# A fourth seven-product pair per gate/up block, with two of its weight sums made in HBM

## The edit

A fourth k pair (6, beside 4, 5 and 7) becomes mixed in every gate/up block, and the order of units changes with it. For all four pairs, two of the four weight sums are now made over the whole width of 5632 columns before the first gate/up block and kept in an HBM tensor `forms` (4 x 2 x 128 x 5632 float32): GpSimd issues a DMA that copies a row tile of `w_up` to both places, and two accumulating DMAs that add a row tile of `w_gate` to one and the second row tile of `w_up` to the other. This is done in 16 parts of 1408 columns, one step every seven units from unit 8 on; each step issues a copy, the adds of the part before, and tells SyncE of the part before that. In the gate/up blocks an up unit of a mixed pair takes one half from `w_up` and one from `forms`, and the other formed sum is loaded into `t3_raw` one unit later. VectorE makes only the other two sums there. Signs of the activation sums change to suit, in the down projection and the last gate too, where VectorE still makes four sums. TensorE now takes the third sum's product last in each mixed pair. The transposes of the activations use banks 2 and 3 instead of 0 and 1.

```diff
+MIXED = (4, 5, 6, 7)
 PLAIN = [g for g in range(UPB) if g not in MIXED]
-SEQ = ([("gate", g) for g in PLAIN[:4]] + [("gate", MIXED[0]), ("up", MIXED[0])] + [("gate", g) for g in PLAIN[4:]]
-       + [("gate", MIXED[1]), ("up", MIXED[1])] + [("up", PLAIN[0])]
-       + [("gate", MIXED[2]), ("up", MIXED[2])] + [("up", g) for g in PLAIN[1:]])
-assert len(SEQ) == 2 * UPB
-FIRST_SEQ = [("gate", g) for g in PLAIN]
-for n, m in enumerate(MIXED):
-    FIRST_SEQ += [("gate", m), ("up", m)] + [("up", g) for g in (PLAIN[n:n + 1] if n < len(MIXED) - 1 else PLAIN[n:])]
-assert len(FIRST_SEQ) == 2 * UPB
+
+
+def gate_up_order(first):
+
+    gates, ups = [("gate", g) for g in PLAIN], [("up", g) for g in PLAIN]
+    pairs = [[("gate", m), ("up", m)] for m in MIXED]
+    if first:
+        seq = gates + pairs[0] + ups[:1] + pairs[1] + ups[1:2] + pairs[2] + pairs[3] + ups[2:]
+    else:
+        seq = gates[:3] + pairs[0] + gates[3:] + pairs[1] + ups[:1] + pairs[2] + ups[1:2] + pairs[3] + ups[2:]
+    assert len(seq) == 2 * UPB
+    return seq
+
+
+FIRST_SEQ, SEQ = gate_up_order(True), gate_up_order(False)
+TURN_BEHIND = 2
 
 
...
+FORM_COLS = FF_A * CB * 11 // 24
+FORM_PARTS = [(lo, q) for lo in range(0, (FF_A + FF_B) * CB, FORM_COLS) for q in range(len(MIXED))]
+FORM_STEP, FORM_START = 7, 8
...
+        forms = nc.dram_tensor("forms", (len(MIXED), 2, P, (FF_A + FF_B) * CB), F32, kind="Internal").ap()
...
-                def gate_up(i, seq):
+                def gate_up(i, seq, follows):
 
                     for j, (side, g) in enumerate(seq):
-                        w = w_gate if side == "gate" else w_up
+                        w, col = w_gate if side == "gate" else w_up, i * CB + at * CB
+                        to = raw[j % RING]
+                        formed_one = side == "up" and g in MIXED
                         if j >= RING and seq[j - RING] in [("gate", m) for m in MIXED]:
                             sp.wait_ge(t4_ready, i * len(MIXED) + (mg + MIXED.index(seq[j - RING][1]) + 1))
-                            fetch(j, w, KU * g, i * CB + at * CB)
+                        elif follows and j < RING and SEQ[j - RING] in [("gate", m) for m in MIXED]:
+                            sp.wait_ge(t4_ready, i * len(MIXED) + (mg + MIXED.index(SEQ[j - RING][1]) + 1 - len(MIXED)))
                         else:
-                            load(i * (2 * UPB) + (u0 + j), j, w, KU * g, i * CB + at * CB)
-
-                gate_up(0, SEQ if at else FIRST_SEQ)
+                            sp.wait_ge(lo_ready, i * (2 * UPB) + (u0 + j - (RING - 1)))
+                        if formed_one:
+                            sp.dma_start(to[:, 1, :], w[:, KU * g + 1, bass.ds(col, CB)]).then_inc(raw_landed[j % RING], 16)
+                            sp.dma_start(to[:, 0, :], forms[MIXED.index(g), 0, :, bass.ds(col, CB)]).then_inc(
+                                form_landed[MIXED.index(g)], 16)
+                        else:
+                            fetch(j, w, KU * g, col)
+                        if j and seq[j - 1] in [("up", m) for m in MIXED]:
+                            q = MIXED.index(seq[j - 1][1])
+                            if not isinstance(i, int) or mg + i + q:
+                                sp.wait_ge(t3_lo_ready, i * len(MIXED) + (mg + q))
+                            sp.dma_start(t3_raw[:], forms[q, 1, :, bass.ds(col, CB)]).then_inc(t3_landed, 16)
+
+
+                if not at:
+                    sp.wait_ge(formed, len(FORM_PARTS))
+                gate_up(0, SEQ if at else FIRST_SEQ, False)
                 with sp.Fori(1, n) as i:
-                    gate_up(i, SEQ)
+                    gate_up(i, SEQ, True)
...
-            pool.wait_ge(g_ready, 1)
-            for u in range(U_QKV, U_WO + 1):
-                for k in range(2):
-                    for s in AT[u][k]:
-                        post(*s)
-            for i in range(2):
-                pool.wait_ge(h_sum, i + 1)
-                rstd(h_rs[i][:], h_ms[i][:], h_s[i][:], 1.0 / D, EPS, h_rstd, i)
+            def copy_form(n):
+
+                lo, q = FORM_PARTS[n]
+                cs = slice(lo, lo + FORM_COLS)
+                second = w_up[:, KU * MIXED[q], cs]
+                g.dma_start(forms[q, :, :, cs],
+                            second.unsqueeze(0).to_broadcast([2, P, FORM_COLS])).then_inc(form_copied, 16)
+
+            def add_form(n):
+
+                lo, q = FORM_PARTS[n]
+                cs = slice(lo, lo + FORM_COLS)
+                pool.wait_ge(form_copied, 16 * (n + 1))
+                g.dma_start(forms[q, 0, :, cs], w_gate[:, KU * MIXED[q], cs], accum_op=ALU.add).then_inc(form_added, 16)
+                g.dma_start(forms[q, 1, :, cs], w_up[:, KU * MIXED[q] + 1, cs], accum_op=ALU.add).then_inc(form_added, 16)
+
+            def tell_form(n):
+
+                pool.wait_ge(form_added, 32 * (n + 1))
+                g.memset(told[:, n:n + 1], 0.0).then_inc(formed, 1)
+
+            for u in range(U_QKV, U_PP):
+                if u == U_QKV + 3 * UPB:
+                    pool.wait_ge(g_ready, 1)
+                if u <= U_WO:
+                    for k in range(2):
+                        for s in AT[u][k]:
+                            post(*s)
+                n, off = divmod(u - FORM_START, FORM_STEP)
+                if not off:
+                    pool.wait_ge(lo_ready, u)
+                    for lag, make in ((2, tell_form), (1, add_form), (0, copy_form)):
+                        if 0 <= n - lag < len(FORM_PARTS):
+                            make(n - lag)
+                if u == U_GUA + UPB:
+                    pool.wait_ge(h_sum, 1)
+                    rstd(h_rs[0][:], h_ms[0][:], h_s[0][:], 1.0 / D, EPS, h_rstd, 0)
+            pool.wait_ge(h_sum, 2)
+            rstd(h_rs[1][:], h_ms[1][:], h_s[1][:], 1.0 / D, EPS, h_rstd, 1)
...
-            def mixed_units(u, j, q, n):
+            def mixed_units(u, j, q, n, turned=None):
 
                 first, last = q == 0, q == len(MIXED) - 1
...
                 product(pair[1][1][:], xT_hi[:, k0, a1], xT_lo[:, k0, a1], uh[:, 0, :], ul[:, 0, :], first, False)
                 product(pair[1][0][:], F_hi[:, q, 1, :], F_lo[:, q, 1, :], uh[:, 1, :], ul[:, 1, :], first,
                         False).then_inc(unit_used, 1)
-                pe.wait_ge(t3_lo_ready, n)
-                product(bg[2][:], F_hi[:, q, 2, :], F_lo[:, q, 2, :], t_hi[:, 2, :], t_lo[:, 2, :], first, last)
                 pe.wait_ge(t24_lo_ready, n)
                 product(bg[1][:], F_hi[:, q, 0, :], F_lo[:, q, 0, :], t_hi[:, 0, :], t_lo[:, 0, :], first, last)
-                product(pair[0][1][:], xT_hi[:, k1, a1], xT_lo[:, k1, a1], t_hi[:, 1, :], t_lo[:, 1, :], False,
+                product(pair[0][1][:], xT_hi[:, k1, a1], xT_lo[:, k1, a1], t_hi[:, 1, :], t_lo[:, 1, :], False, last)
+                pe.wait_ge(t3_lo_ready, n)
+                if turned is not None:
+                    for f in range(2):
+                        pe.wait_ge(ff_free[f], turned)
+                product(bg[2][:], F_hi[:, q, 2, :], F_lo[:, q, 2, :], t_hi[:, 2, :], t_lo[:, 2, :], first,
...
-            def split_mixed(u, j, n, n0_first, between=None):
-
-                act.wait_ge(t1_ready, n)
+            def split_mixed(u, j, n, ready, between=None):
+
+                ready()
                 act.wait_ge(unit_used, u - (RING - 1))
                 f(w_hi[j % RING][:], raw[j % RING][:], ACT.Copy).then_inc(hi_ready, 1)
-                if not n0_first:
-                    act.wait_ge(t_used, n - 1)
-                f(t_hi[:, 2, :], t3_raw[:], ACT.Copy).then_inc(t3_hi_ready, 1)
                 if between:
                     between()
+                if not isinstance(n, int) or n > 1:
+                    act.wait_ge(t_used, n - 1)
                 act.wait_ge(t4_ready, n)
                 f(t_hi[:, 0:2, :], t24_raw[:], ACT.Copy).then_inc(t24_hi_ready, 1)
+
+            def third(n, ready):
+
+                ready()
+                f(t_hi[:, 2, :], t3_raw[:], ACT.Copy).then_inc(t3_hi_ready, 1)
+
+            def split_formed(u, j, n, q, blocks, between=None):
+
+                def first_landed():
+                    act.wait_ge(raw_landed[j % RING], (u - j % RING) * (16 // RING) + 16)
+                    act.wait_ge(form_landed[q], blocks * 16)
+
+                split_mixed(u, j, n, first_landed, between)
+                third(n, lambda: act.wait_ge(t3_landed, blocks * (16 * len(MIXED)) + 16 * (q + 1 - len(MIXED))))
+
...
-            def split_mixed(u, j, n, first, between):
+            def split_sums(u, j, n, between=None):
 
                 jg, ju = (j - 1) % RING, j % RING
-                if first:
-                    wait_read(dve, ("hA", UPB - 2))
-                dve.wait_ge(lo_ready, u)
-                dve.wait_ge(raw_landed[ju], (u - ju) * (16 // RING) + 16)
-                v.tensor_tensor(t3_raw[:], raw[ju][:, 1, :], raw[ju][:, 0, :], ALU.subtract).then_inc(t3_ready, 1)
```

(71 more changed lines are left out.)

50 lines of the change are left out of this document (27 added, 23 removed).

## The program it belongs to

```python
h = h + concat(gated_deltanet, moba_attention) @ w_o     # both from xn @ w_in
hn = rms_norm(h, ffn_norm)
h = h + (silu(hn @ w_gate) * (hn @ w_up)) @ w_down       # w_gate, w_up: 2048 x 5632
gate = sigmoid(rms_norm(h, ple_norm) @ w_ple_gate)
h = h + gate * (p @ w_ple_proj)
```

## The kernel as it stood

| | before |
|---|---|
| time, median of 3 runs | 1308.43 us |
| span of the profiled execution | 1306.8 us |
| TensorE matmul busy | 1299.9 us (99%) |
| VectorE busy | 1041.3 us (80%) |
| ScalarE busy | 710.7 us (54%) |
| GpSimd busy | 57.2 us (4%) |
| moved by DMA | 238.37 MB, 182 GB/s over the span |
| chain that ended last | TensorE 97%, VectorE 2% |

### Its profile

How to read it: one execution, slowest core, us unless ns; L and a number is a source line. 1 busy time by engine, 2 the same in 40 slices (tenths; PEclk the granted TensorE clock), 3 DMA queues, 4 the chain that set the end, 5 groups by cost and what they waited for, 6 DMA issues and landing times.

```text
span 1306.8 us, 18407 instructions
## 1 busy us (share of the span) xinstructions
PE 1299.9 (99%) x6589; PEld 1074.1 (82%) x6589; DVE 1041.3 (80%) x1409; ACT 710.7 (54%) x946; POOL 57.2 (4%) x71
## 2 busy tenths in 40 slices
PE   9999999999999999999999999999999999999998
PEld 8788888888888888888888888888888888888887
DVE  6578885788586668999888978679888987968784
ACT  6576444544455556655555654445555555555653
POOL 5003000221000000000000000000000000000000
PEclk9999999999999999999999999999999999999999
DMA  8555554455444555665566656566666566556554
GB/s 272 178 176 162 160 147 129 146 147 148 145 127 145 178 176 161 215 219 181 188 198 205 204 187 215 182 211 188 195 205 214 181 189 210 190 178 224 178 179 163
DMA packets 126204, 238.37 MB, mean 182 GB/s; under 512 B 9711, under 2 KB 10786, under 8 KB 126138
## 3 DMA queue, kind: packets, MB, share of 16 engines
q1 hardware_dynamic: 126106, 237.48, 58.2%
q10 hardware_dynamic: 32, 0.01, 0.0%
HBM read 235.36 MB, written 2.10 MB: 182 GB/s over the span
## 4 chain that ended last, share of the span: by engine, by line
PE 97%; DVE 2%; ACT 0%; DMA 0%; issue 0%; DVEq 0%; ACTq 0%
PE pair L654 15%; PE pair L656 15%; PE pair L655 15%; PE pair L935 12%; PE pair L937 12%; PE pair L936 12%; PE bg L935 2%; PE bg L936 2%; PE bg L937 2%; PE bg L775 2%; PE bg L845 2%; PE bg L712 1%; PE bg L930 1%; DVE w_lo L1583 1%; PE bg L826 0%; PE bg L687 0%
## 5 line engine op out<-in xcount | busy, mean ns | idle before, releaser
L1583 DVE TENSOR_TENSOR w_lo<-raw,w_hi 128x1024 fp32r<-128x1024 f32 x442 | 533.1, 1222 | 160.7 <-ACT w_hi L1163 158.8
L1163 ACT ACTIVATE w_hi<-raw 128x1024 fp32r<-128x1024 f32 x399 | 416.4, 1056 | 254.6 <-PE pair L656 117.0
L654 PE MATMUL pair<-w_hi,xT_hi 128*128 128x512 f32 x716 | 289.7, 405 | 0.0
L656 PE MATMUL pair<-w_hi,xT_lo 128*128 128x512 f32 x716 | 279.9, 391 | 0.0
L655 PE MATMUL pair<-w_lo,xT_hi 128*128 128x512 f32 x716 | 279.4, 390 | 0.0
L656 PEld LDWEIGHTS pair<-w_hi,xT_lo 128*128 128x128 f32 x716 | 134.5, 188 | 29.1
L654 PEld LDWEIGHTS pair<-w_hi,xT_hi 128*128 128x128 f32 x716 | 134.7, 188 | 26.7 <-DVE w_lo L1583 0.3
L655 PEld LDWEIGHTS pair<-w_lo,xT_hi 128*128 128x128 f32 x716 | 134.9, 188 | 24.7
L1444 ACT ACTIVATE w_hi<-raw 128x1024 fp32r<-128x1024 f32 x43 | 45.7, 1063 | 141.5 <-DVE raw L1915 140.0
L935 PE MATMUL pair<-w_hi,actT_hi 128*128 128x512 f32 x296 | 115.7, 391 | 0.0
L937 PE MATMUL pair<-w_hi,actT_lo 128*128 128x512 f32 x296 | 115.2, 389 | 0.0
(11 more groups left out here) (386 smaller groups left out, 1959.8 us busy)
## 6 DMA issues: line engine op xcount, KB each, us to landing
raw<-in_w_in_dram SPq DMA_DIRECT2D x112, 512.0 KB, 3.8
raw<-in_w_gate_dram SPq DMA_DIRECT2D x88, 512.0 KB, 4.4
raw<-in_w_up_dram SPq DMA_DIRECT2D x88, 512.0 KB, 4.4
raw<-in_w_down_dram SPq DMA_DIRECT2D x88, 512.0 KB, 4.8
raw<-in_w_o_dram SPq DMA_DIRECT2D x32, 512.0 KB, 4.4
raw<-in_w_ple_gate_dram SPq DMA_DIRECT2D x32, 512.0 KB, 4.8
raw<-in_w_ple_proj_dram SPq DMA_DIRECT2D x4, 512.0 KB, 4.3
h<-in_x_dram SPq DMA_DIRECT2D x3, 512.0 KB, 7.8
```

The lines of the kernel that those rows point to most:

```text
L654: mm(banks[t][:], hi[:, ts], wh, start=first, stop=False)
L656: m = mm(banks[t][:], lo[:, ts], wh, start=False, stop=last)
L1163: f(w_hi[j % RING][:], raw[j % RING][:], ACT.Copy).then_inc(hi_ready, 1)
L1583: v.tensor_tensor(w_lo[j % RING][:], raw[j % RING][:], w_hi[j % RING][:].bitcast(F32), ALU.subtract).then_inc(lo_ready, 1)
```

## On the chip

Run time went up by 21.4%.

The changed kernel takes 1586.91 us (median of 4 runs, 1586.33 to 1590.79) against 1308.41 us: a ratio of 1.2135, 95% interval 1.2118 to 1.2153. It is 278.5 us slower. The profiled execution spans 1585.7 us.

The account below looks back on a forecast made before the run. The prediction took TensorE, busy throughout, to set the pace where the change acts, with VectorE close behind. Its terms summed as 1308.4 - 7.3 (fewer matmuls) + 2 (late weight loads) = 1303 us, range 1296 to 1316.

Parts of the forecast that it names:

- 46 MB in all ... some 125 GB/s more brings them to about 0.9: While input weights load, up to 375 us: copies and adding transfers raise the DMA engines from 0.50 to about 0.9.
- Weight loads late, +2 us: During input weight loading: loads land later than 4.4 us, causing only a few short stalls of TensorE, +2 us.
- the 8 us that the ring gives: Input weight loads: four buffers of 12 x 0.220 us each, less 1.06 + 1.22 us for splitting, allow 8 us.
- Three matmuls less in eleven blocks, -7.3 us: Gate/up blocks: eight products become seven, saving 3 x 0.220 x 11 = 7.3 us of TensorE's time, all on the path.
- VectorE keeps its distance: Gate/up blocks: VectorE's work changes by -0.9 us per block while the block shrinks by 0.7 us.
- The third sum's own load: Gate/up blocks: the third sum, consumed last, has some microseconds to spare beside a landing time of 4.4 us.
- The way to the other side: Before the gate/up blocks: adding transfers saturate DMA or hold GpSimd's attention steps, 18 us against 7, about 1319 us; slower 0.24.

## Looking back

### Why the prediction was wrong

The prediction said 1303 us, 1296 to 1316, with 0.66 for faster; measured were 1586.91 us.

**The main cause.** The copy of a weight tile into its two places in HBM was written with the two places as the outermost dimension of the transfer, ahead of the 128 rows. Such a copy of 1.44 MB lands in 45.3 us. There are sixteen; GpSimd waits for each before it adds to it and issues the next, and the first gate/up load waits for them all. So the chain of copies runs from 31 to 763 us and the first gate load moves from 481.2 to 772.1 us. With the rows outermost, and nothing else changed, a copy lands in 15.7 us and the kernel takes 1321.11 us; that accounts for 265.8 of the 278.5 us. With the slow copy kept but two of them in flight, each still took 46.8 us and the kernel 1422.95 us in one run, which shows that the DMA engines and HBM had room and that each copy was slow by itself. With each copy made as two transfers, no source read twice in one and two halves of the columns outermost, the kernel was still slow, 1413.21 us in one run, so neither the repeated source nor the two destinations were the cause. The packets of the first copy, 0.22 us each, moved 1.5 at a time in the mean with the two places outermost, and 12.9 at a time with the rows outermost. The rates fit two of sixteen engines: 1.44 MB in 45.3 us is 32 GB/s, beside 268 GB/s for all engines in the first 40 us. The profile has no row for a single engine, so the number two is read from rates, packets and the edits. The Trainium skill, page "DMA: Bandwidth & Descriptors", section "Rules for kernel authors", says that the slowest dimension of a transfer that is not of size one sets the number of engines, and that a leading broadcast of c copies, c below 16, keeps the whole transfer on at most c of them. The traces agree: 45.3 us to landing with the two places outermost, 15.7 us with the rows.

**The step that failed** was "46 MB in all ... some 125 GB/s more brings them to about 0.9". It treated the bytes as spread over all DMA engines, and so asked only whether the total fits; the sixteen landing times one behind the other, and the first gate load's wait for them, got no term. The engines stood at 0.57 up to 772 us and moved 162 GB/s there: the average was low and the copy was slow, both because of how the transfer was laid out. The diff showed the layout, an `unsqueeze(0)` in front of the 128 rows, and no row of the kernel before could price it, because no transfer there goes from HBM to HBM.

**Weight loads late, +2 us.** This term was mis-sized even with well spread copies: the kernel with rows outermost takes 15.6 us more than the same kernel with all forming transfers left out and as many bytes of other weights loaded in place of the sums (1321.11 against 1305.55). With rows outermost the DMA share was rightly seen, 0.84 from 40 to 380 us for a predicted 0.9. But the prediction set a median landing time against the 8 us that the ring gives, and the loads spread: a median of 7.6 us came with a maximum of 14.4, and ScalarE waited for 24 of the input loads, 59.8 us in all, partly passed on to TensorE; these loads hold 6% of that kernel's chain of waits.

**Three matmuls less in eleven blocks, -7.3 us.** This term came to 2.9 us: with the forming left out the new gate/up part took the kernel from 1308.4 to 1305.55 us. The matmuls did go. But the new order puts the first mixed pair right behind the transposes of the last block's activations, where a plain gate unit stood before, and ScalarE and VectorE handle these transposes before that pair's `t_lo`, the remainders of two of its weight sums. TensorE waits for it in nine blocks of eleven, and the steady block stays at 42.3 us. Making the transposes one unit earlier took the wait away: the block fell to 41.7 us and the kernel by 5.8 us, from 1321.11 to 1315.27. From the first gate load to the last load of the last gate's weights it then takes 795.2 us against 803.9 before, so the saving that was predicted is there once the order lets it through. The prediction counted busy time of each engine and did not follow the order of work across the transposes.

**VectorE keeps its distance.** This held: its work per block fell from 38.8 to 38.2 us, and moving the transposes alone shortened the block, so VectorE did not set it. The third sum's own load held up nothing that the list of TensorE's waits shows.

**The way to the other side.** The prediction named it, held attention steps and adding transfers, and gave it 1319 us. GpSimd's attention steps were held indeed: VectorE waited 113.1 us for one of them, `o_rs`, in three waits. But the adds were not the slow part, with 6.6 and 9.4 us to landing; the copies were, and their sum in a chain was not worked out because their duration was not.

### What to carry to other kernels

Read a transfer's shape before its bytes: put the 128 rows outermost and a broadcast inside, and where a chain of transfers gates a stage, multiply the landing time of one by their number. Total DMA share says little about a transfer that uses few engines, and it says little about the slowest of many loads, which is what a ring of four buffers must cover. When work is taken out of a saturated engine, follow the order of the work around it once: a wait of half a microsecond behind the transposes can eat most of what three matmuls less would give.

### What the runs showed of the hardware that was not expected

- Weight loads were late beside the slow copies although the DMA engines were far from full: they landed in 13.7 us in the median up to 470 us (3.8 us before), though the DMA share from 40 to 380 us was 0.56 (0.51 before). With the copies spread and the share at 0.84 they landed in 7.6 us.
- Adding transfers within HBM were not slow: 0.72 MB landed in 6.6 and 9.4 us beside the weight loads, and in 7.7 and 11.5 us with the spread copies. With two slow copies in flight they took longer, 10.4 and 24.2 us.
- A copy with two as its outermost dimension shows in the packet counts: GpSimd's queue held 28672 / 16 = 1792 more packets of 4 bytes for each copy than with the rows outermost, 14 for each of its 128 rows.
- TensorE's granted clock fell while it waited: 0.57 in the mean from 300 to 400 us, between its two levels of 1.2 and 2.4 GHz, where it was busy for 18.5 of 100 us, and 1.00, 2.4 GHz, again from 900 to 940 us. The chain of waits holds only copies and GpSimd's issues of the adds there, so the clock did not set the time of that stretch.
